# The fourth chunk's queries in a tile of their own, one even list of fillers from the second chunk on, and w_o's pieces behind the merge weights

### What is the reference?

```python
q, k, v, b_gate, c_gate, x_conv, g_att, g_conv = split_projection(rms_norm(x), w_in)
o_att  = stick_breaking(q, k, v, bias)             # 8 heads of 64, strictly causal
y_conv = b_gate * conv3(c_gate * x_conv)
m = sigmoid(g_att) * (o_att @ w_att_out) + sigmoid(g_conv) * (y_conv @ w_conv_out)
x = x + m @ w_o
x = x + (silu(h @ w_gate) * (h @ w_up)) @ w_down   # h = rms_norm(x)
y = rms_norm(x)
```

### What was edited?

The fourth chunk's queries go to a tile that the attention outputs used (`oT[2]`), and the third and fourth chunks' outputs go to `qT[0]` and `oT[1]`. From the second chunk on there is one filler list, whose rate is worked out over all steps that are left; the fourth chunk's query projection joins its other projections. The pieces of w_o have a list of their own, from which one is issued in a step when `trickle` is empty. New waits keep the tiles free of overlap. No arithmetic changes.

```diff
@@ -201,6 +201,8 @@
         hT = [HTR.take([128, 8, 512], BF16) for _ in range(4)]
         ycT = [YCR.take([128, 4, 512], BF16) for _ in range(2)]
         oT = [OTR.take([128, 4, 512], BF16) for _ in range(3)]
+        q_home = [qT[0], qT[1], qT[0], oT[2]]
+        o_home = [oT[0], oT[1], qT[0], oT[1]]
         stk = [AB.take([128, 512]) for _ in range(2)]
         stv = [AB.take([128, 512]) for _ in range(2)]
         kb = [AB.take([128, 512], BF16) for _ in range(2)]
@@ -348,6 +350,12 @@
 
 
         def proj(c):
+            if c == 3:
+
+                return proj_in_order(c)[:-4] + [("g", "q", 3, n) for n in range(1, 4)] + [("g", "kt", 15)]
+            return proj_in_order(c)
+
+        def proj_in_order(c):
             out = []
             for i in range(4 * c, 4 * c + 4):
                 out += [("g", "k", i), ("i", "kcast", i), ("g", "v", i), ("i", "vcast", i)]
@@ -420,6 +428,7 @@
                 emit(*passes.pop(0))
 
         trickle = []
+        wo_pieces = []
 
         def trickle_until(item):
             while item in trickle:
@@ -433,9 +442,8 @@
                     fill.pop(0)
                 elif e[0] == "i" and e[1] == "wm" and e[2] == 0:
                     trickle.extend(("wm", 0, e[3], j) for j in range(3))
-                    fill.pop(0)
-                elif e[0] == "i" and e[1] == "wo":
-                    trickle.extend(("wo", j) for j in range(8))
+                    if e[3] == 2:
+                        wo_pieces.extend(("wo", j) for j in range(8))
                     fill.pop(0)
                 elif e[0] == "i":
                     emit(*e[1:])
@@ -454,7 +462,8 @@
                         if key[:2] == ("G", 0):
                             trickle_until(("wm", 0, key[2], 2))
                         elif key[:2] == ("O", 0):
-                            trickle_until(("wo", 7))
+                            while wo_pieces:
+                                emit(*wo_pieces.pop(0))
                         open_group(key)
                     d = DEPTH[key[0]]
                     n = min(units, d - part[0])
@@ -520,16 +529,18 @@
                 if c == 0:
                     fill += proj(1)
                 elif c == 1:
-                    fill += proj(2) + [("i", "wm", 0, 0)] + [e for e in proj(3) if e[1] != "q"]
-                elif c == 2:
-                    fill += [("g", "q", 3, n) for n in range(4)]
-                    fill += [("i", "wm", 0, 1), ("i", "wm", 0, 2), ("i", "wo")] + merge(0)
-                else:
-                    fill += merge(1) + merge(2)
+
+
+                    m0 = merge(0)
+                    own = m0.index(("i", "sg", 0, 0)) + 1
+                    fill += proj(2) + [("i", "wm", 0, 0)] + proj(3) + [("i", "wm", 0, 1)] + m0[:own]
+                    fill += [("i", "wm", 0, 2)] + m0[own:] + merge(1) + merge(2)
             if dec and dec[0][0] == "K":
                 sample_item(dec.pop(0))
             if trickle:
                 emit(*trickle.pop(0))
+            elif wo_pieces:
+                emit(*wo_pieces.pop(0))
             emit("tri", s)
             if closes(s):
                 emit("carry", rounds.index(s))
@@ -543,8 +554,8 @@
             if s >= 1 and closes(s - 1):
                 emit("factor", rounds.index(s - 1))
             emit("exp3", s)
-            give(rate(starts[c + 1] - 3 - s), True)
-            if c < 2 and s + 2 == starts[c + 1]:
+            give(rate((starts[1] if c == 0 else NS) - 3 - s), True)
+            if c == 0 and s + 2 == starts[c + 1]:
                 give(10 ** 6, False)
             if s + 2 < NS:
                 emit("z", s + 2)
@@ -948,7 +959,7 @@
                     c, dm = key[1:]
                     w = wm_t[(8 * c + dm) % 3]
                     off = {"G": 0, "H": 8, "A": 16, "B": 20}[kd]
-                    rhs = {"G": hT[c % 2], "H": hT[c % 2], "A": oT[c % 3], "B": ycT[c % 2]}[kd]
+                    rhs = {"G": hT[c % 2], "H": hT[c % 2], "A": o_home[c], "B": ycT[c % 2]}[kd]
                     return pe.matmul(out, w[:, off + n, :], rhs[:, n, :], start=st, stop=sp_)
                 if kd == "O":
                     c, tl, hf = key[1:]
@@ -1000,7 +1011,7 @@
                 if s == starts[c]:
                     pe.wait_ge(*drained("kt", 4 * c + 3))
                     pe.wait_ge(*drained("q", c, 3))
-                q = qT[c % 2]
+                q = q_home[c]
                 if is_meta(s):
                     for hq in range(4):
                         ins = pe.matmul(Z[:, 0, :], kTm[:, hq, :], q[:, hq, :], start=hq == 0, stop=hq == 3)
@@ -1364,9 +1375,9 @@
                     if c == 4:
                         dve.tensor_copy(qtok, out[0:NM + ND, :]).then_inc(up, 1)
                     else:
-                        if c >= 2 and n == 0:
-                            dve.wait_ge(z_done, starts[c - 1])
-                        dve.tensor_scalar(qT[c % 2][:, n, :], out, 0.125, None, ALU.mult).then_inc(up, 1)
+                        if c == 2 and n == 0:
+                            dve.wait_ge(z_done, starts[1])
+                        dve.tensor_scalar(q_home[c][:, n, :], out, 0.125, None, ALU.mult).then_inc(up, 1)
                 elif kd == "xc":
                     ci, n = key[1:]
                     dve.wait_ge(*drained("cg", ci, n))
@@ -1434,11 +1445,14 @@
                     k = rounds.index(meta_step[c] - 1)
                     dve.wait_ge(*drained("AV", k))
                     dve.wait_ge(factor_made, k + 1)
+                    if c == 2 and hq == 0:
+
+                        dve.wait_ge(z_done, starts[3])
                     if c == 3 and hq == 0:
-                        dve.wait_ge(*done("A", 0, 7))
+                        dve.wait_ge(*done("A", 1, 7))
                     dve.tensor_tensor(out, out, efin[hq], ALU.mult).then_inc(mv_scaled, 1)
                     dve.wait_ge(mv_scaled, n)
-                    dve.tensor_tensor(oT[c % 3][:, hq, :], out, oF[:, hq, :], ALU.add).then_inc(up, 1)
+                    dve.tensor_tensor(o_home[c][:, hq, :], out, oF[:, hq, :], ALU.add).then_inc(up, 1)
                 elif kd in ("G", "H"):
                     c, dm = key[1:]
                     n = 8 * c + dm
```

### What does the profiler show before the change?

How to read it: one execution, slowest core, us unless ns; L and a number is a source line. 1 busy time by engine, 2 the same in 40 slices (tenths; PEclk the granted TensorE clock), 3 DMA queues, 4 the chain that set the end, 5 groups by cost and what they waited for, 6 DMA issues and landing times.

```text
span 1613.2 us, 22219 instructions; the slowest of 8 cores (1567.6 to 1613.2 us)
## 1 busy us (share of the span) xinstructions
PE 1338.8 (83%) x6723; PEld 530.6 (33%) x6852; DVE 781.1 (48%) x1249; ACT 740.0 (46%) x970; POOL 528.2 (33%) x475
## 2 busy tenths in 40 slices
PE   3999988887757787899677767986676999999998
PEld 2444333222212222233222224432232444444443
DVE  5764478677435677676434356322121344112132
ACT  3321377786567787988667445200010222111111
POOL 1000467675425555665455202223343000000000
PEclk9888799998778899999889779998888999999999
DMA  9621455564755755567699737469999443434121
GB/s 217 135 81 53 131 173 179 158 208 138 176 116 151 247 186 204 174 221 236 140 179 196 169 101 198 109 150 188 164 169 174 96 157 112 83 61 73 27 104 66
DMA packets 74776, 238.07 MB, mean 148 GB/s; under 512 B 9302, under 2 KB 9558, under 8 KB 70438
## 3 DMA queue, kind: packets, MB, share of 16 engines
q0 software_dynamic: 48960, 145.41, 43.5%
q1 hardware_dynamic: 25702, 91.24, 15.9%
HBM read 280.15 MB, written 34.74 MB: 195 GB/s over the span
## 4 chain that ended last, share of the span: by engine, by line
PE 50%; DMA 25%; issue 9%; POOL 6%; DVE 5%; ACT 3%; SPq 1%; DVEq 0%; ACTq 0%; POOLq 0%; another core or an unknown queue 0%
PE ps L974 17%; DMA arena<-cache_k,arena 11%; PE ps L979 10%; DMA arena<-cache_v,arena 9%; PE ps L927 6%; PE ps L952 4%; POOL arena L1604 4%; PE ps L913 3%; PE ps L955 2%; PE ps L1029 2%; DMA arena<-w_m 2%; DVE arena L1284 1%; PE ps L1012 1%; POOL arena L1548 1%; DMA arena<-x1s 1%
## 5 line engine op out<-in xcount | busy, mean ns | idle before, releaser
L974 PE MATMUL ps<-arena 128*128 128x512 bf16 (+1 forms) x1721 | 325.6, 343 | 2.5 <-issue 0.5
L952 PE MATMUL ps<-arena 128*128 128x512 bf16 x744 | 194.8, 404 | 46.9 <-DMA arena<-w_m 33.7
L1106 ACT ACTIVATE arena<-ps,arena 128x1024 f32<-128x1024 f32 (+1 forms) x160 | 165.3, 1033 | 118.1 <-PE ps L1012 64.5
L1232 ACT ACTIVATE arena<-ps 128x512 f32<-128x512 f32 (+1 forms) x110 | 56.3, 512 | 345.5 <-PE ps L974 345.4
L974 PEld LDWEIGHTS ps<-arena 128*128 128x128 bf16 x1760 | 148.3, 99 | 176.7 <-issue 20.3
L1133 ACT ACTIVATE arena<-ps,arena 128x1024 bf16<-128x1024 f32 (+1 forms) x160 | 165.8, 1036 | 66.1 <-PE ps L1030 64.6
L1284 DVE TENSOR_REDUCE arena<-arena 128x16 f32<-128x1024 f32 x128 | 155.3, 1214 | 70.6 <-POOL arena L1604 69.9
L1488 DVE TENSOR_TENSOR arena<-ps,arena 128x512 bf16<-128x512 f32 (+1 forms) x110 | 62.3, 583 | 253.2 <-PE ps L974 247.4
L1604 POOL TENSOR_TENSOR arena<-arena 128x1024 f32<-128x1024 f32 x64 | 150.7, 2355 | 86.2 <-DMA arena<-cache_k,arena 84.2
L1548 POOL DMA_INDIRECT arena<-cache_v,arena x128 | 122.5, 957 | 165.0 <-PE ps L939 132.3
L1548 POOL DMA_INDIRECT arena<-cache_k,arena x128 | 142.5, 1113 | 97.2 <-DVE arena L1284 72.7
(11 more groups left out here) (143 smaller groups left out, 1500.2 us busy)
## 6 DMA issues: line engine op xcount, KB each, us to landing
arena<-w_gu POOLq DMA_DIRECT2D x22, 1024.0 KB, 9.3
arena<-wmb SPq DMA_DIRECT2D x24, 768.0 KB, 6.2
arena<-x SPq DMA_DIRECT2D x32, 512.0 KB, 8.4
arena<-x1s SPq DMA_DIRECT2D x32, 512.0 KB, 5.1
x1s<-arena SPq DMA_DIRECT2D x16, 512.0 KB, 5.1
y<-arena SPq DMA_DIRECT2D x16, 512.0 KB, 2.9
arena<-w_m POOLq DMA_DIRECT2D x24, 256.0 KB, 6.4
wmb<-arena SPq DMA_DIRECT2D x8, 768.0 KB, 4.7
```

The source lines that it names most:

```text
L952: return pe.matmul(out, w[:, off + n, :], rhs[:, n, :], start=st, stop=sp_)
L974: return pe.matmul(out[:, 0:nn], w[:, 0 if kd == "fg" else 1, n, (f % 2) * 128:(f % 2) * 128 + 128], h2[:, n, c0:c0 + nn], start=st, stop=sp_)
L1106: act.activation(e_t[s % 2][:, :, cols(s):512], pz(s)[:, :, cols(s):512], AF.Exp, bias=sbb[:, h:h + 1]).then_inc(e_made, 1)
```

### What were the times without the change?

| | before |
|---|---|
| time, median of 3 runs | 1602.58 us (1600.68 to 1671.99) |
| the profiled execution's own time | 1614.78 us |
| its span, slowest core | 1613.2 us |
| spans of the 8 cores | 1567.6 to 1613.2 us |
| TensorE (PE) busy | 1338.8 us, 83% |
| VectorE (DVE) busy | 781.1 us, 48% |
| ScalarE (ACT) busy | 740.0 us, 46% |
| GpSimd (POOL) busy | 528.2 us, 33% |
| chain that ended last | PE 50%, DMA 25%, issue 9%, POOL 6% |

### Faster or slower?

Change in run time: +0.9%.

The changed kernel takes 1617.93 us (median of 5) against 1600.84 us before (median of 5): a ratio of 1.009 with a 95% interval of 1.0051 to 1.0129, so it is slower, by 14 us at the ratio. The profiled execution took 1623.68 us, its slowest core 1622.1 us.

A forecast was written before the change was run, and what follows sets the result against it. TensorE, together with the key gathers, was taken to bound most of the attention stage, and value gathers from 780 us on. Gains of 20 plus 4, less 2 for new waits, made 22 us: 1580 us, range 1560 to 1603.

The forecast's parts named there:

- TensorE stood still for weights between 400 and 480 us: Attention stage, 400 to 480 us: four w_o pieces issued right ahead of six w_m pieces, with 33.7 us of w_m waits.
- The return from that stretch: From 400 to 480 us, and a little to 520: moving w_o's pieces gives back 20 us likely, 25 us at most.
- the allowance of 2 us for new waits: Deduction from the gain for waits the change adds, place not named: 2 us.
- the first weights would be asked for only two or three steps ahead: First merge weights: their short lead is why 20 us was taken as likely under the ceiling of 25 us.
- The moved fillers: 87 of the fourth chunk's 512 filler matmuls go to chunks two and three: 19 us of TensorE moved, not removed.
- The 4 us for fewer weight reloads: From 780 us on, in the late value-gather part: slightly fewer weight reloads may return 4 us.
- less filler late only lengthens waits on the value gathers: From 780 us on value gathers rule, with 69.0 us of waits, so less filler there only lengthens waits.
- The strongest way to the other side: Chunks two and three: added filler lengthens gather-filled steps, late gathers return nothing, weights arrive late; about 1606 us, no separate chance.

### Why was the prediction wrong?

It forecast 1580 us, 22 us faster; the kernel became 14 us slower (ratio 1.009, 1.0051 to 1.0129).

The main cause of the slower time: in the changed order the loads of weights that GpSimd issues come too shortly before TensorE needs them, at two places. TensorE waits 16.9 us at the first output group, which needs w_o (steps 73 to 78: 27.6 us before, 44.4 after), and 16.5 us for merge weights 1 and 2 (steps 50 to 60: 54.2 us before, 65.8 after). With w_o's load left out steps 73 to 78 took 33.2 us and the ratio fell from 1.009 to 1.004; of the 16.9 us, 6.6 stayed as a wait for the merge's last sum on GpSimd. With weights 1 and 2 issued three pieces at once, and nothing else changed, the ratio fell to 1.0019, and with both edits to 0.9934. The same two edits brought the kernel before to 0.9911, so of the 14 us between the kernels about 4 are left without these waits.

- That TensorE stood still for weights between 400 and 480 us, behind w_o's pieces, was right. The kernel before with only w_o's pieces giving way to the merge weights lost its wait of 12.9 us, and steps 64 to 68 went from 30.7 to 17.1 us.
- The return from that stretch was put at 20 us and was mis-sized. It took all the slack of the stretch as waits behind w_o. Steps 60 to 73 gave back 11.0 us in the changed kernel, and alone in the kernel before the edit was worth 0.5%, 8 us.
- The step that failed is the allowance of 2 us for new waits. Measured on core 0 the new wait at the first output group was 16.9 us, and those on weights 1 and 2 grew by 7.6. The prediction said that w_o's pieces "go one at a time when no merge weight is due", and did not ask when the last of them would be issued. A merge weight has three pieces and feeds 24 filler matmuls, which at seven a step last 3.4 steps; so only steps 61 and 68 were free, and six of the eight pieces were left when the last merge weight was out. They went out in steps 72 to 76, and the output group stands in step 76. The even list had also brought that group from step 85 to step 76.
- The new waits that keep the reused tiles free of overlap could have been meant by the 2 us too. VectorE stood idle for 0.4 us in all before the group of output instructions that has them, so they cost next to nothing.
- That the first weights would be asked for only two or three steps ahead was seen, and taken to cost 5 us less gain. Counted in steps, weight 1 was issued with a step more of lead than before (its first piece in step 49, used in 51; before, 55 and 56), weight 2 with one less (its last piece in the step of its use, 54; before, 59 and 60). But the three pieces of weight 1 now straddle the chunk's closing step, where a key gather between them waited 5.78 us for VectorE. The two waits came to 16.5 us on core 0 against 8.9 before, and with the pieces of each weight issued together they were gone.
- The moved fillers were taken as about neutral, and this nearly held. Steps 30 to 50 grew by 5.4 us and steps 99 to 162 shrank by 4.4. With both edits in both kernels the even list was 3.7 us slower than the old lists, at intervals that overlap: 15.0 us more up to step 99, 14.2 us less behind it. The number moved was put at 87 of 512; by program order the fourth chunk keeps 416, so it is 96.
- The 4 us for fewer weight reloads had no row behind it, and nothing shows it: TensorE loads weights 6852 times in both kernels.
- That less filler late only lengthens waits on the value gathers was not borne out in that form: these waits fell, from 69.0 to 54.0 us on the slowest cores and from 67.0 to 59.0 in the mean of all 8. But part of the saved filler did turn into waiting, for ScalarE, VectorE and GpSimd: from step 99 to 162 TensorE was busy for 14 us less and idle for 7 us more, 62.0 us against 55.0, in the mean of the cores.
- The strongest way to the other side was named as fillers lengthening steps, at 1606 us. It had weights arriving late in it as a side remark, and that was the main cause.

The Trainium skill, DMA: Bandwidth & Descriptors, Anatomy of one DMA — SWDGE (gpsimd) path, fits the time of a transfer issued from GpSimd as 2.0 us plus its bytes over 436e3; for a piece that writes 256 KB and reads 512 that is an estimate of 2.6 us by the first size and 3.2 us by the second. The changed kernel's w_o pieces took 5.4 to 12.6 us to land, 7.3 in the median, beside the key gathers, so the measured time decides here, and the lead has to be counted from it. The same page, SWDGE vs HWDGE vs iDMA, has casting transfers issued from GpSimd alone; this kernel's trace agrees as far as it goes, all loads of w_m and w_o (float to bfloat16) are on GpSimd's queue, and so behind its gathers.

What stays open: why the kernel before with w_o's pieces giving way keeps only 5.6 us of its 14.1 us lead at step 162. No run isolates that. Nor is it settled whether the even list itself costs about 4 us. Leaving out w_o's load takes its traffic away along with the wait, so the runs without it show the two together.

### What carries over to other kernels?

When a load is made to give way to others, work out in which step its last piece is issued and in which step it is needed, and count the landing time (7 us here) and the queue's delay from there. A load on an in-order queue that also runs gathers is issued only when the gather ahead of it may go: put all pieces of a weight that is needed soon ahead of such a gather (here 0.7% for that alone). Ask too what else the consumer needs: here the merge's last sum was ready hardly before the last piece was issued. Evening out fillers moves work and removes none: here, without the waits for weights, the part that got fillers was 15 us longer and the part that lost them 14 us shorter.

### What did the runs show of the hardware?

In the changed kernel with w_o's pieces back in line, eight pieces issued in one burst (five of w_o, three of w_m, from 419.25 us) held TensorE until 438.06 us, 18.8 us after the first issue. Each reads 512 KB of floats, so that is about 4.2 MB, an estimate of 223 GB/s read for them alone, with a few gathers beside. The profile has 168 GB/s moved in that stretch, gathers included, but it counts a piece with the 256 KB that it writes. Merge weights 1 and 2 took 16.5 us of waits when their pieces went out one per step over the chunk's end, and none at those two weights when each one's three pieces were issued in one go (1.72 us for the three of weight 1). The landing took little longer for it: 6.3 us in the median against 5.4, for the pieces issued up to 400 us. The granted clock fell with the waits, to 0.68 in the changed kernel's stretch from 360 to 400 us, and was 0.90 again in the next one.
